# Order of work in a hybrid decoder step on 8 cores: z ahead of the scan, gates and queries shared out by attention head

## The edit

All of z (`c` 2 to 7) is projected ahead of the scan on seven banks. In the second scan group, gates are projected one head ahead: four tiles of a chunk first, then their four silus together on ScalarE (`gated`), then the samples' tile. Queries, scan steps and normalization pieces are shared out between the pieces of the softmax, and ScalarE's exponential of a tile is an item of its own (`exp`). Scores take banks 0 and 1, and transposes, attends, queries and mean squares banks 2 and 3. Weight blocks are loaded in the new order, three more of them ahead of the move of keys and values. In the last stage the load of an x row tile is held back until the next pair of state stores, or the next output tile, has been issued.

```diff
+    LOW = (0, 1); HIGH = (2, 3)
-             [("q", n) for n in range(4)] + [("mg", n) for n in range(4)] + [("v", n) for n in range(4)] + \
+             [("q", 0), ("q", 1), ("mg", 0), ("mg", 1), ("q", 2), ("mg", 2), ("q", 3), ("mg", 3)] + [("v", n) for n in range(4)] + \
              [(k, n) for n in range(4) for k in ("u", "gate")]
...
 
-        units = [("z", c, q) for c in range(4, 8) for q in range(5)]
-        units += [("mk", n, mt) for n in range(2) for mt in range(2)] + [("kT", 0, 0), ("kT", 1, 0)] + [("mv", n, mt) for n in range(2) for mt in range(2)]
+        units = [("mk", n, mt) for n in range(2) for mt in range(2)] + [("kT", 0, 0), ("kT", 1, 0)] + [("mv", n, mt) for n in range(2) for mt in range(2)]
         units += [("q", c, q) for c in range(4) for q in range(5)]
...
         return seq
 
+
+
+        def gates(h, cc):
+            return [("mg", 2 * h + cc, q) for q in range(4)] + [("gated", 2 * h + cc)]
+
+        def queries(h, cc, *qs):
+            return [("q", 2 * h + cc, q) for q in qs]
...
+        seq = F(16) + gates(0, 0) + S(16) + norms(0, 0) + O(16) + F(17) + norms(0, 1) + gates(0, 1) + S(17) + norms(0, 2) + O(17) + norms(0, 3)
+        free = [18, 21, 24, 28, 32]
         for h in range(4):
-            units = [("mg", 2 * h + cc, q) for cc in range(2) for q in range(5)]
-            seq += spread(units, range(16 + 4 * h, 18 + 4 * h))
-            fill = []
-            if h in (0, 1):
-                fill = [("q", 4 + 2 * h + cc, q) for cc in range(2) for q in range(5)]
-            if h == 2:
-                fill = [f for q in range(4) for f in (("square", 0, q), ("mean", 0, q))]
-            if h == 3:
-                fill = [f for q in range(3) for f in (("square", 1, q), ("mean", 1, q))]
-            fill = fill + [None] * (10 - len(fill))
-            at = [("scores", h, 0), 0, ("scores", h, 1), ("front", 18 + 4 * h), 1, ("turn", h, 0), 2, ("attend", h, 0), 3, ("scores", h, 2), ("state", 18 + 4 * h), 4,
-                  ("turn", h, 1), ("out", 18 + 4 * h), ("attend", h, 1), 5, ("scores", h, 3), ("front", 19 + 4 * h), 6, ("turn", h, 2), 7,
-                  ("attend", h, 2), 8, ("state", 19 + 4 * h), ("turn", h, 3), 9, ("out", 19 + 4 * h), ("attend", h, 3)]
-            for a in at:
-                a = fill[a] if isinstance(a, int) else a
-                seq += [a] if a else []
-        return seq + [("square", 1, 3)]
+            steps = [x for n in range(free[h], free[h + 1]) for x in (F(n), S(n), O(n))]
+            fill = {}
+            if h < 2:
+                fill = {("scores", 0): queries(h + 2, 0, 0), ("exp", 0): queries(h + 2, 0, 1), ("scores", 1): queries(h + 2, 0, 2), ("exp", 1): gates(h + 1, 0), ("turn", 1): queries(h + 2, 0, 3),
+                        ("scores", 2): queries(h + 2, 0, 4), ("exp", 2): queries(h + 2, 1, 0, 1), ("scores", 3): queries(h + 2, 1, 2), ("exp", 3): gates(h + 1, 1), ("turn", 3): queries(h + 2, 1, 3),
+                        ("attend", 3): queries(h + 2, 1, 4)}
+            elif h == 2:
+                fill = {("exp", 1): gates(3, 0), ("exp", 3): gates(3, 1)}
+            else:
+                fill = {("scores", 0): norms(1, 0), ("exp", 1): norms(1, 1), ("exp", 2): norms(1, 2)}
+
+            work = [[("scores", h, 0)], [("exp", h, 0)]]
+            for q in range(4):
+                work += [[("turn", h, q)], [("scores", h, q + 1)], [("attend", h, q)], [("exp", h, q + 1)]] if q < 3 else [[("turn", h, q)], [("attend", h, q)]]
+            done = 0
+            for k, piece in enumerate(work):
+                seq += piece
+                upto = len(steps) * (k + 1) // len(work)
+                for x in steps[done:upto]:
+                    seq += x
+                done = upto
+                seq += fill.get((piece[0][0], piece[0][2]), [])
+        seq, late = seq + [("square", 1, 3)], []
+
+        order = []
+        for it in seq:
+            if it[0] == "gated":
+                late = [it, ("mg", it[1], 4)]
+                continue
+            if it[0] not in ("front", "state", "out", "square", "exp"):
+                order += late
+                late = []
+            order.append(it)
+            if it[0] in ("state", "front", "square", "exp"):
+                order += late
+                late = []
+        return order
 
...
 
+        empty = []
+
         def step_out(i):
 
+            refill()
             k = SLOT_OUT[i]
             finished_rows(order[k - 1])
             if k + 2 < 17:
-                residual_rows(order[k + 2])
+                empty.append(order[k + 2])
+
+        def refill():
+            while empty:
+                residual_rows(empty.pop())
 
         for it in last_phase():
...
                 for half in range(2):
                     store_state(it[1], half)
+                refill()
                 for half in range(2):
                     if it[1] + 2 < 16:
                         load_state(it[1] + 2, half)
...
-        for kind, n in BLOCKS[5:19]:
+        for kind, n in BLOCKS[5:22]:
             load(kind, n)
...
-        for kind, n in BLOCKS[19:28]:
+        for kind, n in BLOCKS[22:28]:
             load(kind, n)
...
-        for c in range(2, 4):
+        for c in range(2, 8):
             for q in range(5):
                 project("z", c, q, SEVEN)
...
         def scores(h, q):
-            b = take(PROJ, ("s", h, q), (A, ("attn", h, q, "exp")), n=2)
+            b = take(LOW, ("s", h, q), (A, ("attn", h, q, "exp")), n=2)
...
         def turn(h, q):
-            b = take(PROJ, ("pT", h, q), (A, ("attn", h, q, "pT")))
+            b = take(HIGH, ("pT", h, q), (A, ("attn", h, q, "pT")))
...
-                b = take(PROJ, ("o", h, q, cc), (D, ("attn", h, q, "m", cc)))
+                b = take(HIGH, ("o", h, q, cc), (D, ("attn", h, q, "m", cc)))
...
-            b = take(PROJ, ("ms", g, q), (A, ("ynorm", g, q, "ln")))
+            b = take(HIGH, ("ms", g, q), (A, ("ynorm", g, q, "ln")))
...
+            elif it[0] == "mg" and it[2] < 4:
+                project(*it)
             else:
-                project(*it)
+                project(*it, banks=HIGH)
...
-            elif it[0] == "turn":
+            elif it[0] == "exp":
                 attention_share(*it[1:])
...
-                    if h == 3:
+                    if h == 1:
                         ac.wait_ge(*D.at("ynorm", 0, 3, "scaled"))
...
-        for c in range(2, 4):
+        for c in range(2, 8):
             for q in range(5):
                 evacuate("z", c, q)
...
-            ac.wait_ge(*D.at("attn", 1 + g, 3, "m", 1))
+            if g == 0:
+                ac.wait_ge(*D.at("ssd", 15, "cTe"))
+            else:
+                ac.wait_ge(*D.at("attn", 2, 3, "m", 1))
...
-            elif it[0] == "scores":
-                if it[2] == 0:
-                    exp_scores(*it[1:])
+            elif it[0] == "exp":
+                exp_scores(*it[1:])
             elif it[0] == "turn":
                 turned(*it[1:])
-                if it[2] < 3:
-                    exp_scores(it[1], it[2] + 1)
             elif it[0] == "square":
                 squared(*it[1:])
             elif it[0] == "mean":
                 factors(*it[1:])
-            elif it[0] in ("mg", "q"):
+            elif it[0] == "gated":
+                for q in range(4):
+                    evacuate("mg", it[1], q)
+            elif it[0] == "q" or it[0] == "mg" and it[2] == 4:
                 evacuate(*it)
```

More of the change, by code:

```diff
@@ L321, in fourth_phase @@
     def fourth_phase():
-        seq = []
-        for h in range(4):
-            units = [("mg", 2 * h + cc, q) for cc in range(2) for q in range(5)]
-            seq += spread(units, range(16 + 4 * h, 18 + 4 * h))
-            fill = []
-            if h in (0, 1):
-                fill = [("q", 4 + 2 * h + cc, q) for cc in range(2) for q in range(5)]
-            if h == 2:
-                fill = [f for q in range(4) for f in (("square", 0, q), ("mean", 0, q))]
-            if h == 3:
-                fill = [f for q in range(3) for f in (("square", 1, q), ("mean", 1, q))]
-            fill = fill + [None] * (10 - len(fill))
-            at = [("scores", h, 0), 0, ("scores", h, 1), ("front", 18 + 4 * h), 1, ("turn", h, 0), 2, ("attend", h, 0), 3, ("scores", h, 2), ("state", 18 + 4 * h), 4,
-                  ("turn", h, 1), ("out", 18 + 4 * h), ("attend", h, 1), 5, ("scores", h, 3), ("front", 19 + 4 * h), 6, ("turn", h, 2), 7,
-                  ("attend", h, 2), 8, ("state", 19 + 4 * h), ("turn", h, 3), 9, ("out", 19 + 4 * h), ("attend", h, 3)]
-            for a in at:
-                a = fill[a] if isinstance(a, int) else a
-                seq += [a] if a else []
@@ L340, in fourth_phase, with norms, F, S @@
-        return seq + [("square", 1, 3)]
+        def gates(h, cc):
+            return [("mg", 2 * h + cc, q) for q in range(4)] + [("gated", 2 * h + cc)]
+        def queries(h, cc, *qs):
+            return [("q", 2 * h + cc, q) for q in qs]
```

(11 more changed lines are left out.)

## The computation

```python
hn = rmsnorm(x, norm_g)                              # x: 2048 prompt rows and 64 sample rows a core, width 1024
proj = jnp.einsum('btd,de->bte', hn, w_in)
gm_uv, gm_gate, ssm_z, ssm_xbc, ssm_dt, mem_q, mem_gate = jnp.split(proj, SPLIT_POINTS, axis=-1)
a_out, v_rows = gmlp_branch(gm_uv, ...)              # gelu, layernorm, 128x128 mixing in 8 groups
a_out = a_out * jax.nn.silu(gm_gate)
# mamba2_branch: causal conv and silu, then a scan over chunks of 128 positions, 16 heads in 2 groups:
#   y_diag = (C B^T * decay) xdt; y_off = C h_prev * exp(acum); h = h * exp(acum_end) + chunk_state
#   y = (y + d_skip * xs) * silu(z), RMS-normalized over each group of 512 channels
b_out, ssm_new, conv_new = mamba2_branch(ssm_z, ssm_xbc, ssm_dt, ...)
# memory_branch: 4 heads x 256 channels over 256 memory tokens
s = jnp.einsum('bthd,bmhd->bhtm', qh, mem_k) * (MEM_HEAD_DIM ** -0.5)
o = jnp.einsum('bhtm,bmhd->bthd', softmax(s), mem_v)
c_out = o * jax.nn.silu(gate)
y = x + jnp.concatenate([a_out, b_out, c_out], axis=-1) @ w_out    # then a last rmsnorm
```

## Baseline

| | us |
|---|---|
| median of 3 runs | 1224.55 |
| lowest and highest | 1219.4, 1229.55 |
| the profiled execution's own time | 1226.92 |
| its span (slowest core; cores 1205.9 to 1225.4) | 1225.4 |
| TensorE matmuls busy | 963.3 |
| VectorE, ScalarE, GpSimd busy | 566.8, 593.4, 149.7 |

### One profiled run, no edit

How to read it: one execution, slowest core, us unless ns; L and a number is a source line. 1 busy time by engine, 2 the same in 40 slices (tenths; PEclk the granted TensorE clock), 3 DMA queues, 4 the chain that set the end, 5 groups by cost and what they waited for, 6 DMA issues and landing times.

```text
span 1225.4 us, 18756 instructions; the slowest of 8 cores (1205.9 to 1225.4 us)
## 1 busy us (share of the span) xinstructions
PE 963.3 (79%) x6696; PEld 497.2 (41%) x6696; DVE 566.8 (46%) x968; ACT 593.4 (48%) x920; POOL 149.7 (12%) x177
## 2 busy tenths in 40 slices
PE   2798987787978677785583599699998678885897
PEld 1344444345533334342242244355554334343443
DVE  2789956444542343343644566354333513132242
ACT  3577766995546457366565343254652122222211
POOL 4000010001020000000000013210012023222210
PEclk9999988999998789786687599899999879798899
DMA  9921171109412010041001012765376877777842
GB/s 177 190 57 54 35 80 19 18 7 140 62 15 38 1 18 1 1 52 18 1 1 18 1 36 53 95 89 85 53 121 129 165 187 172 173 172 157 186 131 78
DMA packets 99671, 94.52 MB, mean 77 GB/s; under 512 B 6002, under 2 KB 80018, under 8 KB 99580
## 3 DMA queue, kind: packets, MB, share of 16 engines
q0 software_dynamic: 52928, 43.10, 26.6%
q1 hardware_dynamic: 46652, 50.22, 14.0%
HBM read 116.16 MB, written 20.24 MB: 111 GB/s over the span
## 4 chain that ended last, share of the span: by engine, by line
PE 52%; DMA 15%; DVE 11%; ACT 9%; issue 9%; SPq 1%; POOL 1%; DVEq 0%; ACTq 0%; POOLq 0%
PE pp L657 22%; PE pp L1025 8%; PE pp L923 5%; DMA o_ssm_s<-ar 5%; DVE mix L1223 3%; DMA hn<-w_out 3%; DMA ar<-st_ssm 3%; PE pp L850 2%; ACT ar L1881 2%; DMA y_p<-ar 2%; PE pp L784 2%; DMA mix<-x_p 2%; DVE ar L1408 2%; PE pp L780 1%; DVE mix L1422 1%
## 5 line engine op out<-in xcount | busy, mean ns | idle before, releaser
L657 PE MATMUL pp<-hn,ring 128*128 128x512 bf16 (+1 forms) x1760 | 369.0, 361 | 25.0 <-ACT ar L1881 12.3
L657 PEld LDWEIGHTS pp<-hn,ring 128*128 128x128 bf16 x1760 | 153.6, 100 | 196.4 <-issue 50.6
L1223 DVE SCALAR_TENSOR_TENSOR mix<-pp,ar,mix 128x509 f32<-128x509 f32 (+1 forms) x144 | 97.5, 740 | 20.1 <-ACT mix L1699 19.7
L1556 DVE TENSOR_TENSOR ar<-pp,ar 128x512 f32<-128x512 f32 (+1 forms) x34 | 23.2, 690 | 161.2 <-PE pp L1025 158.5
L1025 PE MATMUL pp<-hn,mix 128*128 128x512 bf16 (+1 forms) x420 | 96.7, 382 | 0.0
L508 POOL TENSOR_TENSOR ar<-ar 128x1 f32<-128x1 f32 (+1 forms) x53 | 39.7, 749 | 379.9 <-DVE ar L1563 144.8
L1025 PE MATMUL pp<-ring,mix 128*128 128x512 bf16 (+1 forms) x300 | 83.0, 432 | 0.0
L2008 ACT CAST ar<-ar 128x512 bf16<-128x512 f32 x32 | 19.6, 618 | 118.7 <-DMA ar<-st_ssm 118.7
L501 POOL DMA_DIRECT2D ring<-w_in x27 | 24.0, 894 | 319.8 <-PE pp L657 288.1
L1025 PEld LDWEIGHTS pp<-hn,mix 128*128 128x128 bf16 (+1 forms) x420 | 41.9, 100 | 51.0 <-issue 3.2
L842 PE MATMUL pp<-ar 128*128 128x128 bf16 x128 | 13.8, 273 | 59.5 <-DVE ar L1408 59.5
(11 more groups left out here) (301 smaller groups left out, 1715.6 us busy)
## 6 DMA issues: line engine op xcount, KB each, us to landing
ring<-w_in POOLq DMA_DIRECT2D x27, 512.0 KB, 10.4
mix<-x_p SPq DMA_DIRECT2D x16, 512.0 KB, 7.0
ar<-ck POOLq DMA_DIRECT2D x16, 512.0 KB, 6.0
ar<-x_p SPq DMA_DIRECT2D x16, 512.0 KB, 5.7
ar<-cv POOLq DMA_DIRECT2D x16, 512.0 KB, 8.6
ar<-st_ssm SPq DMA_DIRECT2D x32, 256.0 KB, 4.4
y_p<-ar SPq DMA_DIRECT2D x16, 512.0 KB, 4.4
o_ssm_s<-ar SPq DMA_DIRECT2D x32, 256.0 KB, 6.1
```

The source lines that it names most:

```text
L657: ins = e.matmul(bank(b)[:, 0:n], w[:, k, (c % 2) * 128:(c % 2) * 128 + 128], hnT[:, k, lo:lo + n], start=k == 0, stop=k == 7)
L1223: e.scalar_tensor_tensor(to, row[:, 0:509 + kk] if q == 0 else row[:, kk:kk + 509], cwc[:, c, 1 + kk:2 + kk], to, ALU.mult, ALU.add).then_ ...
```

## Measured

New time over old: 0.9426, so faster.

| us | before | after |
|---|---|---|
| median | 1223.41 | 1153.65 |
| lowest and highest | 1219.4, 1229.55 | 1148.04, 1156.29 |
| profiled execution's span, slowest core | 1225.4 | 1152.2 |
| spans of the eight cores, median | 1215.8 | 1143.6 |
| TensorE, VectorE, ScalarE, GpSimd busy | 963.3, 566.8, 593.4, 149.7 | 946.8, 569.5, 536.2, 150.7 |

The changed kernel takes 0.9426 of the time before (95% interval 0.9387 to 0.9465), about 70 us less. Four runs of each were taken here. Executions in which the cores of one die ran at a lowered clock are left out of every comparison, which leaves a single one for the last experiment.

A forecast was written before the change was run, and what follows sets the result against it. The kernel was taken as bound by TensorE and what feeds it. Savings of 18 + 45 + 25 + 8 = 96 us from 1224.5 gave about 1128 us, range 1075 to 1180.

The forecast's parts named there:

- First scan half: Scan, 205 to 390 us: z projected ahead and earlier weight requests save 18 of 29.8 us of TensorE's waits.
- Second half: Scan with attention, 390 to 705 us: gates and scan steps between softmax pieces, separate score banks, save 45 of 81.8 us.
- Clock: Second half: denser work holds TensorE's clock longer, saving an estimated 25 us of some 210 us busy time.
- Last stage: Output stage: x loads that wait for y_p stores no longer stand ahead of state stores, saving 8 us.
- The way to slower: Softmax: scores no longer run two ahead, transposes wait over 3.7 us, clock stays 0.61, 1245 us; chance of slower 0.03.
- The first stage: Up to about 205 us: TensorE was said to run nearly without a break.

The follow-up runs named there:

- the last experiment: The changed kernel with the gates of a head and two of its four scan steps in a block ahead of the head; 1213.55 us, a single execution.

## Looking back

### Why the prediction was right in sum and wrong in its parts

The main cause of the measured gain is that projections which need nothing from the softmax were put between an exponential and the transpose that waits for it. The waits of the transposes fell from 59.5 us to 23.4 us, and the stage behind the softmax (v) began at 641.9 us instead of 702.1 us. With the gate projections moved back out of these gaps into blocks between the heads, and all else as changed, the transposes waited 45.1 us and v began at 671.9 us: the gates' place is 30.0 of the 60 us. The other 30 us are not taken apart by a run. In the traces, a wait of 9.7 us for a weight block is gone, and the transposes wait 14.4 us less than before even with the gates in blocks; whether the queries' place, the scan steps' place or the banks did that is open. With two of each head's four scan steps put back beside the gates as well, v began 25.8 us later still, at 697.7 us, but 22.8 of these are a new wait: eight batches of gates between scan steps, in each of which a fifth tile waits 3.8 us for a bank that the batch holds. The transposes waited 42.1 us there, so that run does not show that the scan steps' place gained anything.

- **1128 us forecast, 1153.65 measured**, inside the range of 1075 to 1180. The sum said 96 us, and about 70 came: the terms for the first half, the waits of the second half and the clock came out too large, that of the last stage too small. So part of the error cancelled.
- **First scan half, 18 us forecast from taking z's silus from between the scan's exponentials: this step failed.** It counted how long TensorE waited for ScalarE (20.1 us) as if that wait were removable. Its last step's output came at 356.5 us before, at 360.4 us as changed and at 356.4 us with z put back into it; so put back, the kernel took 1148.61 us (0.9357 of before, against 0.9426), with 32 loads of ScalarE's function tables instead of 4. The projections had been covering the scan's own chain; without them TensorE waits 6.8 us less for ScalarE's exponentials (15.8 instead of 22.6), but 7.6 us instead of 2.1 for VectorE's state update, and its idle time stays the same (28.6 and 28.4 us). The prediction had named that effect and left only 12 us to it. Of the same term, the 9.7 us wait for a weight block did go; it lay behind the end of this half, and no run took the weights' order alone.
- **The Trainium skill, "ScalarE: Activation LUTs", section "Rules for kernel authors", advises grouping functions of one table set before switching.** Its "What ACT_TABLE_LOAD costs" puts a switch at about 2.66 us with the drain; here the load shows 1.28 us and the next activation starts 1.30 us after it, so the measured number is used. What the rule is worth here depends on who waits. In the first half, no loss shows with the z projections and 28 more loads put back. In the second half 16 more loads, with nothing else moved, made v begin 13.2 us later and the kernel take 1163.55 us, 9.9 us more; most of the added wait is that of the mean squares of the normalization, whose squares stand behind a batch on ScalarE.
- **Second half, 45 us of waits forecast from filling the gaps of the softmax and from separate banks: nearly right in size, and right for the transposes alone.** TensorE's idle time there fell by 46.6 us, 9.7 of which are the weight wait that stood in the first term, so 37 for 45. The transposes wait 8 times instead of 16, 23.4 us instead of 59.5. The two other waits that the forecast named hardly fell: projections waiting for a bank from 12.3 to 10.5 us, attends from 11.4 to 10.6 us. The forecast held back because the last two heads have no queries left to fill with, but 28 of the 36 us of the transposes came there (43.4 to 15.2): head 2 has the gates of head 3, head 3 has normalization pieces, and each has all of its four scan steps between its softmax pieces instead of two.
- **Clock, 25 us forecast: 19 measured.** The same matmuls were busy 232.65 us at a granted clock of 0.77 and are busy 213.40 us at 0.87. In the last two heads, forecast as short of filling, the slices of 30 us from 570 us on had 0.61, 0.61, 0.84 and 0.67 before; the lowest one after, the last whole slice of the half, has 0.77. Over the whole half the clock was 0.83 with the gates moved out of the gaps; no run moved the clock without the filling.
- **Last stage, 8 us forecast: too small by about half.** With the x rows loaded at once again, ahead of the state stores, the kernel took 1173.53 us, and its last stage 13.7 us more. The forecast took a third of the 25 us that stores of y rows have on the chain that ended last. With the loads at once, the queue of loads and stores waited 59.4 us for those stores instead of 29.9, and also 77.7 us instead of 53.0 for state stores; that each wait for a y row also held back a state store and the state load behind it is argued from the queue's order.
- **The way to slower** (no tile of scores running ahead, so that all transposes wait longer than 3.7 us and the time is 1245 us, a figure that was not worked out) did not come: those that wait take 2.9 us on average (23.4 / 8). The transposes were the right place to look: with the gates moved out of the gap, 14 transposes waited 45.1 us and the kernel took 1189.63 us.
- **What the change gave back or left:** about 3 us between v and the output; 8.6 us more of waits of the mean squares (9.8 to 18.4 us), which the forecast did not have; and new waits of 7.6 us for the silus of a batch, since its four tiles hold all four banks. The 16 table loads fewer of the second half are worth 10 to 13 us at the price measured above, if they cost the same where they stood. They come with the batches, and the forecast had no term for them.
- **The first stage was misread:** the prediction has TensorE running nearly without a break up to about 205 us, but it was busy 152.9 of these 205 us, and 7.5 of the first 31. No term rests on it.

### What to carry to other kernels

Order independent work by the gap that it fills: put the largest piece directly behind the instruction that starts a chain on other engines, and in front of the one that waits for it. The same gate projections gave 30 us by their place alone. If a batch fills every bank, see what frees the first one: where the batch stood between scan steps, the next tile waited 3.8 us each time. Before taking work off one engine, ask what TensorE would wait for next; if the moved work was what covered the next chain, nothing comes of it. In a queue that waits in order, a load that needs an earlier store's end belongs behind stores whose data are about to be ready. And when a run confirms a time, read its waits too: one here met its forecast through another wait than the one forecast.

### What the runs showed of the hardware

A load of ScalarE's tables between silu and exponential took 1.28 us of ScalarE's time in every row read here. Sixteen more of them in the second half cost 0.62 us (by the totals) to 0.83 us (by v's start) each; in the first half 28 more, put back together with their projections, cost nothing that shows. And more idle time of TensorE went with a lower granted clock in the same half. The idle time was 67 us as changed, 86 us with the gates in blocks, 104 us with scan steps beside them and 114 us before; the clock was 0.87, 0.83, 0.80 and 0.77, and a matmul took 147, 153, 158 and 161 ns in the mean (213.40 us for 1450, 225.45 for 1474, 232.64 for 1470, 232.65 for 1444 recorded ones).
